# Feed-forward stages: TensorE's steps written out, VectorE's work in blocks, new slots for the last down step, the norm spread in two parts

## The diff under test

In `ffn_phase`, TensorE's steps 3 to 10 are written out in place of the loop (the other engines keep theirs). On VectorE the work on the second hidden block and the split of the next step's first unit are cut into blocks of 352 columns or halves of 512, one ahead of each of 14 adds. In the last step, unit 4 moves from slot 1 to slot 0, and unit 5 is split in two halves, of which TensorE awaits the first before the down product and the second before tile 12. `pe_spread` takes the blocks that it is to do; in the feed-forward stages and in the input projection it is called for blocks 0 and 1 after the first unit and for block 2 after the second.

```diff
-    def pe_spread(self, pe, banks):
+    def pe_spread(self, pe, banks, blocks=range(NTB)):
         pe.wait_ge(self.rs_ready, 1)
-        for b in range(NTB):
+        for b in blocks:
             if b >= len(banks):
                 pe.wait_ge(self.rb_ready, b - len(banks) + 1)
...
+        def slot_of(s, u):
+            return 0 if isinstance(s, int) and s == NS and u == 4 else u % 3
+
         def slot_free(eng, s, u):
-            if u == 0:
+            if isinstance(s, int) and s == NS and u == 4:
+                wait(eng, up_done, s * 4)
+            elif u == 0:
                 wait(eng, up_done, s * 4)
...
-                wait(sp, lo_done, nth(s, u) - (1 if u == 0 and sv > 0 else 2 if sv == NS else 3))
+                slot = slot_of(s, u)
+                wait(sp, lo_done, nth(s, u) - (1 if u == 0 and sv > 0 else 2 if sv == NS and u == 5 else 3))
...
+        halves = [slice(0, KC * P // 2), slice(KC * P // 2, KC * P)]
...
+        def split_last_hi(act):
+            act.wait_ge(loaded[2], nth_in_slot(NS, 5) * 16)
+            slot_free(act, NS, 5)
+            for w in halves:
+                act.activation(w_hi[:, 2, w], raw[:, 2, w], ACT.Copy).then_inc(hi_done, 1)
+
+        def split_last_lo(dve):
+            for n, w in enumerate(halves):
+                dve.wait_ge(hi_done, nth(NS, 5) + n)
+                dve.tensor_tensor(w_lo[:, 2, w], raw[:, 2, w], w_hi[:, 2, w], ALU.subtract).then_inc(lo_done, 1)
...
+            def up_evac_block(s, b):
+                dve.wait_ge(up_done, s * 4 + 4)
+                wait(dve, prod_done, s * 2 + 1)
+                ins = dve.tensor_tensor(up[:, token_block(b)], ps_u[:, b, 0:TB], buf.rb[:, token_block(b)], ALU.mult)
+                if b == NTB - 1:
+                    ins.then_inc(up_out, 1)
...
+            def split_lo_half(s, half):
+                dve.wait_ge(hi_done, nth(s, 4 if isinstance(s, int) and s == NS else 0))
+                w = halves[half]
+                ins = dve.tensor_tensor(w_lo[:, 0, w], raw[:, 0, w], w_hi[:, 0, w], ALU.subtract)
+                if half == 1:
+                    ins.then_inc(lo_done, 1)
...
-                    for n in range(24):
-                        add_tile(s, sv, n)
-                        if n % 2 == 0 and between:
-                            between.pop(0)()
...
+                for n in range(24):
+                    if has_up and n < 3:
+                        up_evac_block(s, n)
+                    elif has_up and 4 <= n < 7:
+                        product_block(s, n - 4)
+                    elif has_up and 9 <= n < 12:
+                        hidden_lo_block(s, sv, n - 9)
+                    elif has_up and 13 <= n < 15:
+                        split_lo_half(s + 1, n - 13)
+                    add_tile(s, sv, n)
...
                         if c == KC - 1:
                             mm.then_inc(up_done, 1)
+                            norm.pe_spread(pe, nbanks, ((0, 1), (2,))[u])
...
-                norm.pe_spread(pe, nbanks)
...
+                    slots = [slot_of(s, 4), slot_of(s, 5)]
                     for n in range(24):
                         d, b = n // NTB, n % NTB
+                        if sv == NS and n == 12:
+                            pe.wait_ge(lo_done, nth(s, 5) + 1)
...
-            steps(pe, step)
+            for s in range(NS + 1):
+                step(s, s)
```

More of the change, by code:

```diff
@@ L411, in nth_in_slot @@
             if isinstance(s, int) and s == NS:
-                return 2 * s
+                return 2 * s + (1 if u == 4 else 0)
             return s * 2 + (0 if u < 3 else 1)
@@ L449, in load @@
             def load(s, sv, u):
-                wait(sp, lo_done, nth(s, u) - (1 if u == 0 and sv > 0 else 2 if sv == NS else 3))
+                slot = slot_of(s, u)
+                wait(sp, lo_done, nth(s, u) - (1 if u == 0 and sv > 0 else 2 if sv == NS and u == 5 else 3))
                 src = wgu[bass.ds(s * 4 + u, 1)] if u < 4 else wd[bass.ds(s * 2 + (u - 6), 1)]
-                sp.dma_start(raw[:, u % 3, :], src.rearrange("a p n -> p (a n)")).then_inc(loaded[u % 3], 16)
+                sp.dma_start(raw[:, slot, :], src.rearrange("a p n -> p (a n)")).then_inc(loaded[slot], 16)
             if x_src is not None:
@@ L470, in _ @@
             steps(sp, step)
+        halves = [slice(0, KC * P // 2), slice(KC * P // 2, KC * P)]
         def split_hi(act, s, u):
-            act.wait_ge(loaded[u % 3], nth_in_slot(s, u) * 16)
+            slot = slot_of(s, u)
+            act.wait_ge(loaded[slot], nth_in_slot(s, u) * 16)
             slot_free(act, s, u)
-            act.activation(w_hi[:, u % 3, :], raw[:, u % 3, :], ACT.Copy).then_inc(hi_done, 1)
+            act.activation(w_hi[:, slot, :], raw[:, slot, :], ACT.Copy).then_inc(hi_done, 1)
         def split_lo(dve, s, u):
@@ L514, in step @@
                     hidden(s, sv, 0)
-                if sv > 0:
+                if sv == NS:
+                    split_last_hi(act)
+                elif sv > 0:
                     split_hi(act, s, 5)
@@ L570, in up_evac, with product_block, hidden_lo_block @@
                                   ALU.mult).then_inc(up_out, 1)
+            def up_evac_block(s, b):
[4 more added lines that the diff above has]
+                    ins.then_inc(up_out, 1)
+            def product_block(s, b):
+                dve.wait_ge(gate_silu, s * 2 + 2)
+                dve.wait_ge(up_out, s * 2 + 2)
+                t = token_block(b)
+                ins = dve.tensor_tensor(gate[:, t], gate[:, t], up[:, t], ALU.mult)
+                if b == NTB - 1:
+                    ins.then_inc(prod_done, 1)
+            def hidden_lo_block(s, sv, b):
+                dve.wait_ge(hid_hi_done, s * 2 + 2)
+                t = token_block(b)
+                ins = dve.tensor_tensor(hid_lo[:, sv % 2, 1, t], gate[:, t], hid_hi[:, sv % 2, 1, t], ALU.subtract)
+                if b == NTB - 1:
+                    ins.then_inc(hid_lo_done, 1)
+            def split_lo_half(s, half):
[4 more added lines that the diff above has]
+                    ins.then_inc(lo_done, 1)
             def product(s, j):
@@ L593, in step @@
                 has_up = sv < NS
-                last_up = isinstance(s, int) and s == NS - 1
                 if has_up:
@@ L600, in step @@
                     split_lo(dve, s, 3)
-                if sv > 0:
+                if sv > 0 and has_up:
                     split_lo(dve, s, 4)
@@ L606, in step @@
                     hidden_lo(s, sv, 0)
-                if sv > 0:
+                if sv == NS:
+                    split_last_lo(dve)
+                elif sv > 0:
                     split_lo(dve, s, 5)
-                between = []
                 if has_up:
                     gate_evac(s, 1)
[L612 to L621, removed]
-                    for n in range(24):
-                        add_tile(s, sv, n)
-                        if n % 2 == 0 and between:
-                            between.pop(0)()
[L626 to L629, removed]
+                if sv == 0:
+                    split_lo(dve, s + 1, 0)
+                    up_evac(s, 1)
+                    product(s, 1)
+                    hidden_lo(s, sv, 1)
+                    return
+                wait(dve, added, (s - 1) * 24)
+                if sv == 1:
+                    dve.wait_ge(u_lo_ready, KC)
+                    dve.wait_ge(norm.sq_ready, KC)
+                    if res is not None:
+                        dve.wait_ge(res.stored, 16 * KC)
+                for n in range(24):
[8 more added lines that the diff above has]
+                    add_tile(s, sv, n)
+                if sv == NS:
+                    after.add(dve, [KC - 1])
             for s in range(LOOP_FROM):
@@ L699, in step @@
                         for j in range(2):
-                            mm = mm3(pe, ps_d[:, n % 2, 0:TB], w_hi[:, 1 + j, w], w_lo[:, 1 + j, w],
+                            mm = mm3(pe, ps_d[:, n % 2, 0:TB], w_hi[:, slots[j], w], w_lo[:, slots[j], w],
                                      hid_hi[:, par, j, t], hid_lo[:, par, j, t], j == 0, j == 1)
                         mm.then_inc(down_tile, 1)
-            steps(pe, step)
+            for s in range(NS + 1):
+                step(s, s)
 class Units:
@@ L878, in _ @@
                         mm.then_inc(wu.used, 1)
+                        norm.pe_spread(pe, nbanks, ((0, 1), (2,))[k])
                 if c < KC - 1:
                     norm.pe_sum(pe, psn[:, 1, :], c)
-            norm.pe_spread(pe, nbanks)
             with pe.Fori(1, N_IN // 2) as i:
```

## The program it belongs to

```python
def _rmsnorm(x, g):
    y = x * lax.rsqrt(jnp.mean(x * x, axis=-1, keepdims=True) + NORM_EPS)
    return y * g

def _swiglu(x, wg, wu, wd):
    return (jax.nn.silu(x @ wg) * (x @ wu)) @ wd

h = h + 0.5 * _rmsnorm(_swiglu(_rmsnorm(h, ffn1_pre_g), ffn1_wg, ffn1_wu, ffn1_wd), ffn1_post_g)
u = _rmsnorm(h, mix_pre_g) @ w_in        # then attention and the recurrent mixer
...
h = h + 0.5 * _rmsnorm(_swiglu(_rmsnorm(h, ffn2_pre_g), ffn2_wg, ffn2_wu, ffn2_wd), ffn2_post_g)
```

## Where the time went without the edit

| what | value |
|---|---|
| median of three runs | 3735.7 us |
| span of the profiled execution | 3731.6 us |
| TensorE matmuls busy | 3411.4 us, 91% of the span |
| VectorE, ScalarE busy | 1652.6 us (44%), 940.5 us (25%) |
| down tile's add, L590, 480 of them | 520 ns each |
| `up` out of PSUM, L569, 128 x 1056, at 338.65 us | 1.25 us |
| last add of the first feed-forward stage | 819.77 us |

### Its profile

The page is one execution under the profiler, slowest core; times in us unless marked ns, Lnnn a source line. Parts: engine busy times, 40 slices in busy tenths (PEclk is TensorE's granted clock), DMA queues, the critical chain, the costliest instruction groups (busy, mean ns, idle before and its releaser), DMA issues. The chain is left out here.

```text
span 3731.6 us, 69336 instructions
## 1 busy us (share of the span) xinstructions
PE 3411.4 (91%) x28749; PEld 3048.5 (82%) x28749; DVE 1652.6 (44%) x2947; ACT 940.5 (25%) x1651; POOL 396.4 (11%) x452
## 2 busy tenths in 40 slices
PE   7999999989999899989998888869979999999877
PEld 6999999978999735766665677759959999999866
DVE  3344334354222154434445777745053343343464
ACT  3111111122000103534443344433241111111231
POOL 0000000010000001013332343420010000000112
PEclk9999999989999898989998899979989999999988
DMA  2111011113222303017553010123031111111132
GB/s 106 35 57 46 34 52 46 40 52 134 91 91 91 130 14 116 9 57 237 192 195 105 18 32 26 20 99 118 29 135 46 51 40 45 51 40 46 38 128 100
DMA packets 118746, 279.25 MB, mean 75 GB/s; under 512 B 46036, under 2 KB 57108, under 8 KB 117940
## 3 DMA queue, kind: packets, MB, share of 16 engines
q1 hardware_dynamic: 100052, 199.87, 15.9%
q0 software_dynamic: 18432, 75.51, 5.8%
HBM read 231.41 MB, written 43.80 MB: 74 GB/s over the span
## 5 line engine op out<-in xcount | busy, mean ns | idle before, releaser
L79 PE MATMUL f_psg<-f_u_hi,f_w_hi 128*128 128x352 f32 x1056 | 347.7, 329 | 47.5 <-DVE f_u_lo L359 23.4
L590 DVE TENSOR_TENSOR c_x<-c_x,f_psd 128x352 f32<-128x352 f32 x480 | 246.4, 520 | 318.9 <-PE f_psd L81 318.9
L79 PE MATMUL f_psd<-f_hid_hi,f_w_hi 128*128 128x352 f32 x1056 | 350.8, 332 | 18.1 <-DVE c_x L590 9.7
L475 ACT ACTIVATE f_w_hi<-f_raw 128x1024 fp32r<-128x1024 f32 x132 | 136.8, 1054 | 912.0 <-PE f_psd L81 352.2
L81 PE MATMUL f_psg<-f_u_hi,f_w_lo 128*128 128x352 f32 x1056 | 342.9, 325 | 0.0
L80 PE MATMUL f_psg<-f_u_lo,f_w_hi 128*128 128x352 f32 x1056 | 342.8, 325 | 0.0
L80 PE MATMUL f_psd<-f_hid_lo,f_w_hi 128*128 128x352 f32 x1056 | 342.1, 324 | 0.0
L81 PE MATMUL f_psd<-f_hid_hi,f_w_lo 128*128 128x352 f32 x1056 | 341.8, 324 | 0.0
L79 PE MATMUL f_psu<-f_u_hi,f_w_hi 128*128 128x352 f32 x1056 | 341.2, 323 | 0.4 <-DVE f_w_lo L479 0.4
L80 PE MATMUL f_psu<-f_u_lo,f_w_hi 128*128 128x352 f32 x1056 | 338.9, 321 | 0.0
L81 PE MATMUL f_psu<-f_u_hi,f_w_lo 128*128 128x352 f32 x1056 | 338.6, 321 | 0.0
(11 more groups left out here) (401 smaller groups left out, 7054.1 us busy)
## 6 DMA issues: line engine op xcount, KB each, us to landing
f_raw<-in_ffn_gu SPq DMA_DIRECT2D x88, 512.0 KB, 4.2
f_raw<-in_ffn_d SPq DMA_DIRECT2D x44, 512.0 KB, 3.9
proj<-in_out SPq DMA_DIRECT2D x36, 528.0 KB, 2.9
inw_raw<-in_w_in_units SPq DMA_DIRECT2D x36, 512.0 KB, 3.9
h<-c_x SPq DMA_DIRECT2D x24, 528.0 KB, 2.9
c_x<-proj SPq DMA_DIRECT2D x16, 528.0 KB, 4.5
mgw_raw<-in_merge_units SPq DMA_DIRECT2D x16, 512.0 KB, 4.8
plw_raw<-in_ple_units SPq DMA_DIRECT2D x8, 640.0 KB, 4.2
```

The source lines that it names most:

```text
L79: pe.matmul(out, w_hi, x_hi, start=start, stop=False)
L475: act.activation(w_hi[:, u % 3, :], raw[:, u % 3, :], ACT.Copy).then_inc(hi_done, 1)
L590: dve.tensor_tensor(a, a, ps_d[:, n % 2, 0:TB], ALU.add).then_inc(added, 1)
```

## Measured

Run time went down by 1.2%.

The changed kernel takes 3684.9 us (median of 4 runs, 3680.1 to 3691.3) against 3731.8 us for the kernel before, timed beside it (4 runs): ratio 0.9882, 95% interval 0.9866 to 0.9898. It is faster by 46.9 us by the medians, 44 us by the ratio. The prediction had the direction, but 28 us, and a range that ended at 3694.

The account below looks back on a forecast made before the run. The prediction took TensorE to set the time in both feed-forward stages, with only its idle gaps to win. Its terms, 10 + 8 + 8 + 2 = 28 us, off 3735.7 gave 3708 us, range 3694 to 3724.

Parts of the forecast that it names:

- The down steps' late adds: Feed-forward down steps: VectorE's 1.25 us work between adds makes TensorE wait 36 times, 9.7 us; 8 us expected back.
- The blocks' size: VectorE's down-step work: a third of it, about 0.42 us, and an add of 0.52 us fit into one 0.95 us tile.
- The way to be slower that the prediction feared: Blocks' extra waits make adds late: 0.24 us on 12 tiles in 20 steps, about 3765 us; slower by over 0.5%: 0.04.
- The loop's returns: TensorE's loop in both feed-forward stages: gaps taken for the loop's own jump; straight code wins about 10 us.
- The last down step: Both stages: shorter weight-split waits win 4.4 us, and 4 us more if the clock stays unhalved; 8 us in the sum.
- The spread in two parts: Norm's spread, three places: splitting it hides a 0.5 us bank wait and a little of what follows; 2 us won.

## Looking back

### Why the prediction was wrong in size

The direction and every place of the gain but one were right; the time, 3684.9 us, came out below the range (3694 to 3724) because the largest term was a third of what it measured: that makes 16 of the 23 us between 3708 and 3684.9. Another 3.9 us are the kernel before, which took 3731.8 us beside it and not the 3735.7 that the forecast started from.

**The down steps' late adds: forecast 8 us, measured 24 us. This is the step that failed, and the main cause of the measured gain.** VectorE's whole operations of 1.25 us between two adds keep a tile's bank from TensorE. The prediction read what such a late add costs from the idle time ahead of the matmul, 36 waits, 9.7 us, and took that for the whole price. A matmul's record here is 0.32 us long while matmuls start 0.16 us apart, so the first 0.16 us of every delay hide in the overlap, and a delay shorter than that shows no idle. Besides, the matmul behind a late one came 0.27 us after it instead of 0.16. By starts, a down step loses about 1.2 us, not 0.5: 24.23 us against 23.06 with the work in blocks (the third down step of the first stage), and so some 24 us in the 20 of them. With the blocks alone put into the old kernel it took 3701.4 us against 3726.0, 24.6 us faster; with the whole operations put back into the changed kernel the two stages took 24.0 us longer in the traces, from the first down step on. The Trainium skill says of this (Perfetto Trace Analysis, section "Summary: the profiler window per engine type") that TensorE's records run to an estimated end; the trace agrees in so far as records of 0.32 us overlap at starts of 0.16 us.

**The blocks' size: forecast 0.42 us, measured 0.52.** The forecast took a third of 1.25 us. A block of 352 columns takes as long as an add of the same size, not a third of an operation of 1056 (1.25 us). Starts follow one another 0.44 and 0.52 us apart, together 0.96 us, the length of a tile: it fits, with nothing to spare. The way to be slower that the prediction feared, blocks that make the adds late, did not come: no wait for an add is left.

**The loop's returns: forecast 10 us, measured 13.8 us by the starts of the profiled execution (8.7 in the first stage, 5.1 in the second), 7.6 us by time (4 to 13).** The gap ahead of a round's first matmul is put down to VectorE's weight split by the profile; the prediction took it for the loop's own jump. That is right. With TensorE's program written out and VectorE's left alone the gaps vanished. The gaps differ between executions: in the kernel with the blocks alone, which keeps the loop, the three returns of the first stage cost 11.9 us and those of the second nothing. Each of the first stage's three gaps in the kernel before has one packet of the instruction queue in it (the DMA view of the kernel before, 361.0 to 364.5 us: queue, packets, MB, share):

```profile
q8 instruction: 1, 0.02, 1.7%
```

and the round between the first gap and the second has eight (364.1 to 504 us):

```profile
q8 instruction: 8, 0.13, 0.4%
```

In the second stage, across the two returns that show no gap (3054 to 3356 us), that queue moves nothing; all the traffic is on this one:

```profile
q1 hardware_dynamic: 3600, 13.11, 12.9%
```

In the kernel with the blocks alone the second stage's loop moves none on it either, and none of its returns has a gap. So a round's code was fetched again where the return had a gap and not where it had none, and what is waited for is most likely TensorE's code. Written out, TensorE's program moves packets on that queue throughout (seven from 364 to 504 us) without a gap, so the fetch alone does not stop it. Why one stage's rounds are fetched again and the other's are not stays open, and that the fetch sets the gap's length was not tested. The Trainium skill has a rule that fits (Runtime: NRT & Kernel Launch, "Instruction fetch mechanics"): a taken branch whose target is not among the pages held forces a fetch of it before execution goes on. The trace agrees: packets where there is a gap, none across the two returns without one.

**The last down step: forecast 8 us, measured 7 to 9 us.** One weight split early and the other in halves were to shorten the wait, and with it the slow clock behind it. The last two down steps, both stages together, took 106.9 us before and 97.8 us with everything but the blocks, 9.1 us less; with the blocks in both they took 102.2 and 95.4 us, 6.8 us less. The new slots were not run alone; why the two differences are not alike was not tested, but the clock fell at different moments behind the long wait: in the first stage of the kernel before the first matmul behind it already took 0.66 us, in that of the kernel with the blocks alone 0.43 us. The wait fell from 3.60 to 1.50 us, as forecast, and the clock, which had been granted at 0.50 (1.2 of 2.4 GHz) after the long wait, stayed at 1.00 after the short one.

**The spread in two parts: forecast a gain of 2 us, measured a loss of some 2.5 to 4 us in the traces.** With the spread whole again in the changed kernel it took 3686.3 us, by time no different from 3684.9; in the traces the stretches around the spread are 0.35, 0.30 and 1.8 us shorter with it whole, by their narrower part 1.0, 1.0 and 2.1. The second unit's nine matmuls used to run while ScalarE and VectorE made the root and the reciprocal. With the first two spreads ahead of that unit, TensorE meets the reciprocal's wait first. TensorE's timeline in the first stage, kernel after:

```profile
46.70 0.86 PE L276 MATMUL f_psd<-n_rs,c_ones 1*128 1x352 f32 x4 [1.41 <-DVE n_rs L268]
...
49.14 0.85 PE L276 MATMUL f_psd<-n_rs,c_ones 1*128 1x352 f32 x2
```

and kernel before:

```profile
45.95 0.86 PE L276 MATMUL f_psd<-n_rs,c_ones 1*128 1x352 f32 x4
47.35 0.85 PE L276 MATMUL f_psd<-n_rs,c_ones 1*128 1x352 f32 x2 [0.55 <-ACT n_rb L282]
```

A wait of 0.55 us for a bank was traded for 1.41 us, and the third spread now stands behind the unit. The 4.02 us until the gate's evacuation follow it in both. The prediction saw the bank's wait and did not ask what the second unit had been covering.

Added up over the two stages of the profiled executions: 24.0 + 13.8 + 9.1 less 2.0 us, by which the stretches ahead of the first down step grew (the spread, and what differs from execution to execution there), is 44.9 us, against 45.1 us by the stages' own lengths (1611.3 to 1566.2 us).

### What to carry to other kernels

Size a stall of TensorE by the starts of its matmuls, not by the idle time ahead of one: where records overlap, short stalls are shown too small or not at all, and many short ones were here the largest term. An engine that must free a bank once per tile may have between two such frees only work that fits into the tile; cut it to that size (here a block and an add, 0.96 us by their starts, in a tile of 0.96 us). Before moving an instruction ahead of another, ask what wait the other one covers.

### What was not expected of the hardware

A loop's return on TensorE cost 2.5 to 3.3 us of idle time or nothing, in the same program, and some of these gaps cost more than themselves. In the second stage of the kernel before, the return ended at 3361.51 us after 3.32 us of idle, and then (windows of that kernel):

```profile
3363.00:3365.00 2.00, 2.00 (x8) 2.00 (x8) 0.00 (x0) 0.00 (x0) 0.00 (x0) 0.50 0.93 350
```

the clock was granted at half, and the four units behind the return took 47.47 us instead of 45.81. After the gap of 2.60 us in the first stage the clock was 1.00. The gap's length alone does not decide it: in the kernel before the clock stayed at 1.00 behind 2.68 us too (508 to 510 us), and in the kernel with the blocks alone it was 0.50 (504 to 506 us) behind a gap of 2.46 us.
